# Modulation chunks moved between stages, and the residual stream kept in SBUF across the layer boundary

### Which function is being tuned?

```python
s_l, s_c = jax.nn.silu(c), jax.nn.silu(c_ctx)
for i in range(DEPTH):
    m_l = jnp.split((s_l @ w_mod[i] + b_mod[i])[:, None, :], 6, axis=-1)
    m_c = jnp.split(s_c @ w_mod[i] + b_mod[i], 6, axis=-1)
    h = concat([modulate(rms_norm(x_c, g_pre_mix[i]), m_c[0], m_c[1]),
                modulate(rms_norm(x_l, g_pre_mix[i]), m_l[0], m_l[1])])
    proj = h @ w_in[i]
    # ... three mixers: attention, RWKV-7, neighbourhood attention
    x_l = x_l + m_l[2] * rms_norm(y_l @ w_out[i], g_post_mix[i])
    h_l = modulate(rms_norm(x_l, g_pre_ffn[i]), m_l[3], m_l[4])
    f_l = ec_moe(h_l, ...)         # 16 experts, each takes its top 64 (latent) and 32 (context) tokens
    x_l = x_l + m_l[5] * rms_norm(f_l, g_post_ffn[i])
    # ... the same for the context tokens in layer 0
```

### Which lines change?

- The gates stage gets a third weight slot for its six chunks, loads three at once and two more as slots come free. Its norm's reciprocals are taken on 24 columns of token sums and spread by matmuls, and the products for `kd` and the exclusive sums change engines.
- The readout stage makes no modulation chunk. Chunks 10 and 11 are made in the routing stage, beside the top-k; the second four expert weight parts are loaded after the normed rows there.
- Chunks 0 to 3 of layer 1 are loaded into the expert weight slots at the end of the last expert, and multiplied and folded in `ffn_out`.
- One region `g.x` of SBUF holds the activations at the layer boundary. `ffn_out` adds on VectorE into it, ScalarE squares each tile behind the add, and the projection takes tiles and sums from there. Before layer 0 the inputs are loaded into `g.x` and squared in the modulation stage. `mix_out` no longer stores the stream; it still reads it.
- The same region also serves as `mixT`, as the routing's normed rows and as buffers of the experts.

```diff
             def _(sync):
                 for k in range(n):
                     m.load(sync, k, 0)
-                    if k < 2:
-                        m.load_rows(sync, k, 0)
+                    m.load_rows(sync, k, 0)
+                for i, (src, tiles) in enumerate(zip(stream_in, (slice(0, NTC), slice(NTC, NT)))):
+                    sync.dma_start(g.x[:, tiles, :], src.rearrange("(t p) n -> p t n", p=P)).then_inc(x_loaded[i], 16)
                 for k in range(n):
                     m.store(sync, k)
-                    if k + 2 < n:
-                        m.load_rows(sync, k + 2, 0)
                 m.wait_stored(sync, n)
...
+                for t in range(NT):
+                    act.wait_ge(x_loaded[int(t >= NTC)], 16)
+                    if t:
+                        act.wait_ge(squared, t)
+                    act.activation(junk[:, :], g.x[:, t, :], ACT.Square, accum_out=g.stats[:, t:t + 1]).then_inc(squared, 1)
...
@@ -333,12 +337,11 @@
 def projection_buffers(g, a):
 
     j = Buffers()
-    j.x, j.stats = a.sb("pj_x", [P, NT, D]), a.sb("pj_stats", [P, 24])
...
@@ -487,9 +490,6 @@
 
             @block.sync
             def _(sync):
-                sync.wait_ge(g.stream_copied, 32)
-                for t in range(NT):
-                    sync.dma_start(j.x[:, t, :], g.stream[t * P:(t + 1) * P, :]).then_inc(j.x_loaded[t], 16)
...
-                       [ns[:, 0, n, :] for n in range(2)], [ns[0:2, 1, n, :] for n in range(2)])
+        third = a.sb("rg_mod_w", [P, KD, MOD_W])
+        m = Modulation(g, "rm", list(range(4, 4 + MOD_N)), 3, 3).buffers(
+            a, [slots[:, 0, :, :], slots[:, 1, :, :], third[:, :, :]], part,
...
+                for k in range(3):
+                    m.load(sync, k, layer)
+                for k in range(3):
+                    m.load_rows(sync, k, layer)
+                m.load(sync, 3, layer)
+                m.load(sync, 4, layer)
                 for k in range(MOD_N):
-                    m.load(sync, k, layer)
-                    m.load_rows(sync, k, layer)
-                    if k >= 1:
-                        m.store(sync, k - 1)
-                m.store(sync, MOD_N - 1)
+                    m.store(sync, k)
+                    if k + 3 < MOD_N:
+                        m.load_rows(sync, k + 3, layer)
+                    if k + 5 < MOD_N:
+                        m.load(sync, k + 5, layer)
...
-                dve.wait_ge(gated, 8)
-                for db in range(4):
-                    way = slice(None) if db < 2 else slice(None, None, -1)
...
+                link(dve.tensor_scalar(inv[:, :], inv[:, :], 1e-12, None, ALU.max))
+                dve.reciprocal(inv[:, :], inv[:, :]).then_inc(inverted, 1)
+                scan(2)
+                dve.wait_ge(spread_out, 1)
+                nkk4 = r.nkk[:, :, :].rearrange("p b (h n) -> p b h n", h=2)
+                dve.scalar_tensor_tensor(nkk4, nkk4, -1.0, spread_z, ALU.mult, ALU.mult).then_inc(normed, 1)
+                scan(3)
...
@@ -1484,15 +1534,6 @@
...
-        w = [g.fm[:, 0:6, :].rearrange("p a b -> p (a b)")[:, 0:KD * MOD_W].rearrange("p (k n) -> p k n", k=KD),
-             a.sb("ro_mod_w", [P, KD, MOD_W])[:, :, :]]
-        m = Modulation(g, a, "rn", [10, 11, 0, 1, 2, 3], w,
-                       g.fm[:, 7:11, :].rearrange("p a b -> p (a b)")[:, 0:2 * MOD_W].rearrange("p (s n) -> p s n", s=2),
-                       [mps[:, :]], [sps[0:2, :, :].rearrange("p a b -> p (a b)")])
...
                 sync.dma_start(g.w_out_sb[:, :, :], at(g.w_out, layer).rearrange("(k p) n -> p k n", p=P)).then_inc(g.w_out_loaded, 16)
-                with sync.If(layer < DEPTH - 1):
-                    for k in range(MOD_HERE, MOD_HERE + MOD_NEXT):
-                        m.load(sync, k, following)
-                        m.load_rows(sync, k, following)
-                        m.store(sync, k - 2)
-                    for k in (MOD_HERE + MOD_NEXT - 2, MOD_HERE + MOD_NEXT - 1):
-                        m.store(sync, k)
-                    m.wait_stored(sync, MOD_HERE + MOD_NEXT)
-                with sync.If(layer == DEPTH - 1):
-                    for k in range(MOD_HERE):
-                        m.store(sync, k)
-                    m.wait_stored(sync, MOD_HERE)
                 sync.wait_ge(mo_rows_loaded, 32)
 
...
@@ -1559,13 +1585,6 @@
...
-                with pe.If(layer < DEPTH - 1):
-                    for k in range(MOD_HERE, MOD_HERE + MOD_NEXT):
-                        m.multiply(pe, k)
...
-
-                def body(n, t):
-                    sync.wait_ge(s.added, n + 1)
...
                 sync.dma_start(f.wr[:, :, :], at(g.w_router, layer).rearrange("(k p) n -> p k n", p=P)).then_inc(s.rows_loaded, 16)
-                tiles(sync, body)
                 sync.wait_ge(s.rows_loaded, 80)
-                sync.wait_ge(s.stored, 16 * nl)
-                with sync.If(layer < DEPTH - 1):
-                    sync.wait_ge(s.stored_ctx, 16 * NTC)
...
@@ -1889,7 +1890,7 @@
     LO, HI = slice(0, NE), slice(32, 32 + NE)
     with ExitStack() as stack:
         a = Scope(nc, stack)
-        hn = a.sb("rt_hn", [P, NT, D])
+        hn = g.x
...
@@ -1919,11 +1925,18 @@
                     sync.dma_start(g.summed[t * P:(t + 1) * P, :], zero[:, :]).then_inc(cleared, 16)
                 for n in range(LEAD):
                     sync.dma_start(f.w_raw[:, n, :, :], lead_part(g, layer, n)).then_inc(f.w_loaded[n], 16)
-                for n in range(LEAD, RAW_SLOTS):
-                    sync.dma_start(f.w_raw[:, n, :, :], expert_part(g, layer, 0, n - LEAD)).then_inc(f.w_loaded[n], 16)
+                for k in range(MOD_HERE):
+                    m.load_rows(sync, k, layer)
                 for t in range(NT):
                     sync.wait_ge(norm.shifted, t + 1)
                     sync.dma_start(g.normed[t * P:(t + 1) * P, :], hn[:, t, :]).then_inc(rows_stored, 16)
+                    if t in (1, 2):
+                        m.load(sync, t - 1, layer)
+                for n in range(LEAD, RAW_SLOTS):
+                    sync.dma_start(f.w_raw[:, n, :, :], expert_part(g, layer, 0, n - LEAD)).then_inc(f.w_loaded[n], 16)
+                for k in range(MOD_HERE):
+                    m.store(sync, k)
+                m.wait_stored(sync, MOD_HERE)
                 sync.wait_ge(cleared, 16 * NT)
                 sync.wait_ge(rows_stored, 16 * NT)
...
@@ -1966,6 +1985,9 @@
                 for t in range(NT):
                     mm = pe.transpose(aps[:, t * P:(t + 1) * P], aff[:, t, :], g.ident)
                 mm.then_inc(aff_turned, 1)
+                for k in range(MOD_HERE):
+                    m.multiply(pe, k)
+                    m.join(pe, k)
                 pe.wait_ge(lists_ready, 1)
...
@@ -2009,11 +2031,11 @@
     with ExitStack() as stack:
...
-        xg = a.sb("ex_xg", [CAP, 2, D])
+        xg = g.x[0:CAP, 0:2, :]
...
@@ -2084,6 +2108,11 @@
                 for u in range(2):
                     for i in steps(u == 1):
                         load(NE - 2 + u, u, i, u == 1)
+                with sync.If(layer < DEPTH - 1):
+                    for k, i in enumerate((1, 3, 9, 11)):
+
+                        low_made(sync, LAST, i, True)
+                        f.next_mod.load(sync, k, following)
...
@@ -2335,51 +2364,84 @@
 def ffn_out(nc, g, f, layer):
...
                     sync.dma_start(y[:, t, :], g.summed[t * P:(t + 1) * P, :]).then_inc(y_loaded[t], 16)
                 for i in (1, 0):
                     load_mod_row(sync, g, gate, 5, i, rows_loaded[i])
                 with sync.If(layer < DEPTH - 1):
-                    store(lambda t: g.stream[t * P:(t + 1) * P, :], order)
+                    for k in range(MOD_AHEAD):
+                        m.load_rows(sync, k, following)
+                    for k in range(MOD_AHEAD):
+                        m.store(sync, k)
+                    store(lambda t: g.stream[t * P:(t + 1) * P, :], order, g.stream_stored)
+                    m.wait_stored(sync, MOD_AHEAD)
                 with sync.If(layer == DEPTH - 1):
-                    store(lambda t: g.out[0, (t - NTC) * P:(t - NTC + 1) * P, :], order[:NT - NTC])
...
+                    t = order[n]
                     act.wait_ge(y_loaded[t], 16)
                     if n:
                         act.wait_ge(s.squared, n)
                     act.activation(junk[:, :], y[:, t, :], ACT.Square, accum_out=st[:, 3, t:t + 1]).then_inc(s.squared, 1)
-                act.wait_ge(s.var, 1)
-                act.activation(st[:, 1, :], st[:, 0, :], ACT.Sqrt).then_inc(s.root, 1)
+
+                def root():
+                    act.wait_ge(s.var, 1)
+                    act.activation(st[:, 1, :], st[:, 0, :], ACT.Sqrt).then_inc(s.root, 1)
+
+                with act.If(layer < DEPTH - 1):
+                    for n in range(NT):
+                        if n in (1, 3, 5):
+                            m.keep(act, n // 2)
```

(186 more changed lines are left out.)

146 lines of the change are left out of this document (73 added, 73 removed).

### What does the profiler show before the change?

One profiled execution on the slowest core, in us unless ns is written; L12 is line 12 of the kernel. 1 busy time (PEld: TensorE's weight loads), 2 busy tenths in 40 slices (PEclk: granted clock), 3 DMA queues, 4 the chain that ended last, 5 costly groups with the idle time before them and its releaser, 6 DMA issues. The chain is left out here.

```text
span 3027.1 us, 55348 instructions
## 1 busy us (share of the span) xinstructions
PE 2472.5 (82%) x23076; PEld 1918.0 (63%) x23076; DVE 1912.4 (63%) x2233; ACT 1347.9 (45%) x1540; POOL 582.3 (19%) x442
## 2 busy tenths in 40 slices
PE   2998877688665999999926997857966599999993
PEld 0997653486354777777716995626845567777772
DVE  1343666564434999899933336765643589998994
ACT  2212544232222767777723115533313267777772
POOL 2111002443231121111022010025421201111102
PEclk7998997799785999999968999978987599999996
DMA  7210003103525999999934100040032599999993
GB/s 265 73 49 25 1 1 109 65 4 115 201 87 220 359 385 379 382 382 381 367 114 154 61 8 25 1 172 3 4 133 110 227 346 383 387 379 379 387 375 122
DMA packets 132612, 576.75 MB, mean 191 GB/s; under 512 B 12528, under 2 KB 35824, under 8 KB 82944
## 3 DMA queue, kind: packets, MB, share of 16 engines
q1 hardware_dynamic: 125232, 548.50, 47.2%
q0 software_dynamic: 7168, 25.17, 3.5%
HBM read 537.88 MB, written 38.90 MB: 191 GB/s over the span
## 5 line engine op out<-in xcount | busy, mean ns | idle before, releaser
L2178 ACT ACTIVATE ff_w_hi<-ff_w_raw 128x2048 fp32r<-128x2048 f32 x376 | 720.1, 1918 | 308.2 <-PE ex_gp L2102 128.5
L2225 DVE TENSOR_TENSOR ff_w_lo<-ff_w_raw,ff_w_hi 128x2048 fp32r<-128x2048 f32 x376 | 835.5, 2285 | 14.8 <-ACT ff_w_hi L2178 14.8
L2247 POOL DMA_INDIRECT summed<-ex_ye,ex_sent x32 | 90.7, 2835 | 917.5 <-issue 683.7
L2096 PE MATMUL ex_up<-ff_w_hi,ex_xe_hi 128*96 128x512 f32 x512 | 203.8, 398 | 5.9 <-ACT ff_w_hi L2178 5.9
L2096 PE MATMUL ex_gp<-ff_w_hi,ex_xe_hi 128*96 128x512 f32 x512 | 205.3, 401 | 3.3 <-DVE ex_xe_lo L2280 3.3
L2096 PE MATMUL ex_yp<-ff_w_hi,ex_hidT_hi 128*96 128x512 f32 x512 | 203.2, 397 | 3.7 <-DVE ex_hidT_lo L2280 3.7
L2097 PE MATMUL ex_gp<-ff_w_hi,ex_xe_lo 128*96 128x512 f32 x512 | 203.1, 397 | 0.0
L2097 PE MATMUL ex_yp<-ff_w_hi,ex_hidT_lo 128*96 128x512 f32 x512 | 203.0, 397 | 0.0
L2097 PE MATMUL ex_up<-ff_w_hi,ex_xe_lo 128*96 128x512 f32 x512 | 201.6, 394 | 0.0
L620 PE MATMUL pj_ps<-pj_w_hi,pj_hT_hi 128*128 128x256 f32 (+1 forms) x576 | 163.7, 284 | 3.4 <-DVE pj_w_lo L545 3.4
L620 PE MATMUL pj_ps<-pj_w_hi,pj_hT_lo 128*128 128x256 f32 (+1 forms) x576 | 162.5, 282 | 0.0
(11 more groups left out here) (336 smaller groups left out, 5578.0 us busy)
## 6 DMA issues: line engine op xcount, KB each, us to landing
ff_w_raw<-w_e_gate SPq DMA_DIRECT2D x128, 1024.0 KB, 6.9
ff_w_raw<-w_e_up SPq DMA_DIRECT2D x128, 1024.0 KB, 10.1
ff_w_raw<-w_e_down SPq DMA_DIRECT2D x128, 1024.0 KB, 8.6
rk_pmh<-w_mod SPq DMA_DIRECT2D x12, 2048.0 KB
pj_w<-w_in SPq DMA_DIRECT2D x20, 1024.0 KB, 5.3
mod_w<-w_mod SPq DMA_DIRECT2D x4, 2048.0 KB, 16.2
fm<-w_mod SPq DMA_DIRECT2D x4, 2048.0 KB, 9.6
ro_mod_w<-w_mod SPq DMA_DIRECT2D x4, 2048.0 KB, 11.3
```

What stands on the lines that cost most here:

```text
L2096: pe.matmul(out[:, half, :], hi(2 * q + i), w_hi[:, i, cols], start=(q == 0 and i == 0), stop=False)
L2178: act.activation(f.w_hi[:, n % HI_SLOTS, :, :], f.w_raw[:, n % RAW_SLOTS, :, :], ACT.Copy).then_inc(s.hi, 1)
L2225: eng.tensor_tensor(f.w_lo[:, n % HI_SLOTS, :, :], f.w_raw[:, n % RAW_SLOTS, :, :], f.w_hi[:, n % HI_SLOTS, :, :].bitcast(F32), ALU.subtra ...
L2247: pool.indirect_dma_start(g.summed[:, :], bass.IndirectOffsetOnAxis(sent[:, u:u + 1], 0), ye[:, u, :], None, compute_op=ALU.add).then_inc( ...
```

### How long did it take before?

| what | value |
|---|---|
| three timed runs | 3024.68, 3032.15, 3034.52 us |
| profiled execution, its own time | 3029.01 us |
| span of the profile | 3027.1 us |
| mean granted TensorE clock | 0.898 of full speed |
| PE busy | 2472.5 us (82%) |
| DVE busy | 1912.4 us (63%) |
| ACT busy | 1347.9 us (45%) |
| POOL busy | 582.3 us (19%) |
| HBM read and written | 537.88 MB, 38.90 MB |

### Did it help?

Run time went down by 2.5%.

The changed kernel takes 2955.10 us (median of four runs, 2950.19 to 2960.95) against 3033.34 us of the kernel before (four runs, 3024.68 to 3039.02). The ratio is 0.9751, with a 95% interval of 0.9728 to 0.9774: 78 us less, 2.5%. The two profiled executions have spans of 3027.1 and 2959.1 us, 68.0 us apart; the profiled execution of the changed kernel (2960.95 us) is the slowest of its four.

What follows compares the result with a forecast made beforehand. Stages were taken to end with their last chain of waits, mostly modulation chunks or a DRAM trip of the activations. 34 + 30 + 11 + 9 + 2 - 4 = 82 us takes 3032 to 2950 us, range 2928 to 2980.

Steps and rivals of the forecast that it cites:

- Gates: Gates stage, both layers: three weight slots, loads ahead and less VectorE work end it 17 us earlier each, 34 us.
- Readout: Readout without chunks: layer 0 gap 16.6 to about 2 us, matmuls some 7, together 22 us; layer 1 8 us.
- Routing: Routing stages: two added chunks, mostly hidden by the top-k but with GpSimd beside VectorE, cost 2 us a layer.
- Layer boundary: Last stage of layer 0 to next norm: squares follow the adds, norm starts near 1590 us, 11 us gained.
- Start: Program start: the first norm's sums, at 61.4 us, stand behind the activations' load and squares; 9 us gained.
- End: End of the program: the output's end gains about 2 us.
- The dropped stores of `mix_out`: End of `mix_out`: it did not wait for these stores, so dropping them gains 0.

### Why was the prediction right, and where its terms were off?

2950 us was forecast, within 2928 to 2980, and 2955.10 us was measured. The main cause of the 78 us is that the modulation chunks no longer hold up the gates and readout stages. The readout has no chunks any more. In the gates stage they still end last, but in layer 0 their last rows are stored at 540.2 instead of 560.2 us, mostly since their weights are loaded ahead. In the profiles the gates went from 77.1 and 74.2 to 57.9 and 58.1 us and the readouts from 70.6 and 54.5 to 46.7 and 46.0 us, together 67.6 us. With two weight slots and the old order of loads put back alone, the gates took 74.0 and 74.2 us, and with the old arithmetic as well 75.4 and 76.9; with the chunks put back into the readout (six in layer 0, two in layer 1), that stage took 70.1 and 53.3 us.

- **Gates, forecast 34 us, measured 35.3.** The step was that the chunks, held apart in pairs by two slots, set the end, and that slots together with less VectorE work give 17 us a layer. The waits of the kernel before in the gates of layer 0 (who waited for whom, us in total, times, longest) name the transfer:

```profile
ACT rk_pmh L172 <- PE rg_ns L157: 29.1, 4, 14.4
PEld rg_ns L157 <- DMA rk_pmh<-w_mod: 22.5, 4, 12.3
PE rg_ns L157 <- DMA rk_pmh<-w_mod: 17.9, 2, 11.3
```

  and in the changed kernel's list the wait for `w_mod` is gone, with ScalarE's wait down to

```profile
ACT rk_pmh L176 <- PE rg_ns L161: 7.0, 5, 2.3
```

  The prediction lumped two causes. The load order with the third slot is the larger, 16.1 us a layer when undone alone. The shorter arithmetic gives 9 us a layer when undone alone, but with two slots 1.4 and 2.6 us: it counts only once the chunks end sooner than VectorE's old work. In the changed kernel they again end last: VectorE's last long instruction ends at 533.1 us, GpSimd's last fold at 539.9. The forecast of 17 us a layer was an estimate without a working-out, and it came out as 19.1 and 16.1. How the 16.1 us split between the third slot and the earlier issues is not known, as they were only undone together.

- **Readout, forecast 22 and 8 us, measured 23.9 and 8.4.** The step was right, that in layer 0 VectorE was done 16.6 us before the next stage opened, and that two chunks stood between the read tiles. The gap went to 2.2 us (forecast about 2), and VectorE was done 9.5 us sooner after the start of the stage (forecast 7). The chunks put back cost 23.4 us in layer 0 and 7.2 in layer 1.

- **Routing, forecast 4 us lost, measured nothing.** Two chunks fit beside the top-k: 61.1 us with them and 61.1 without, in each layer. The mis-sized term was the slowing of VectorE by GpSimd beside it, 2 us a layer. While GpSimd folds (899.7 to 905.8 us) a search of the top-k takes 0.68 us, the same as before the change. By the shapes in the rows the eight best values (48x8, `rt_best`) go in by the short instruction ahead, and the search reads the 48x512 of `rt_work`:

```profile
904.76 0.08 DVE L2016 MATCH_VALUE_LOAD rt_where<-rt_best,rt_work 48x8 f32 x1
904.84 0.68 DVE L2016 FIND_INDEX8 rt_where<-rt_best,rt_work 48x8 uint32<-48x512 f32 x1
```

- **Layer boundary, forecast 11 us, measured 4.9.** This is the step that failed in size: the four chunks beside the last adds were priced too low. With all chunks put back into the readout, and none at the boundary, the way from the start of `ffn_out` to the next norm is 43.6 us instead of 51.0, so they cost 7.4. The forecast had allowed 44.7 us for this way with the chunks in it. Of the 7.4, 4.3 us lie ahead of the adds (16.5 against 12.1 us until the first sums are ready), where ScalarE copies three chunks between its squares, and 3.6 us in the adds (17.6 against 14.1 us), where GpSimd folds beside VectorE; the way from the last add to the norm is 0.5 us shorter with them. The stay in SBUF itself is worth 10.3 us here: with the trip through DRAM put back alone, the way took 61.3 us.

- **Start, forecast 9 us, measured 7.2 at the norm.** The squares vanish from the path, but the norm then waits 4.2 us for its modulation rows. With the trip through DRAM put back alone, 5.9 us of this were lost.

- **End, forecast 2 us, measured 3.7. The dropped stores of `mix_out`, forecast 0,** are at most small: 95.6 to 95.4 us in layer 0; in layer 1 it went from 65.5 to 63.8 us, but a second profile of the kernel before shows 64.5.

By the stages the change gains some 83 us, as was forecast (82). That the two sums lie so close is partly luck: the layer boundary and the start gave 7.9 us less than forecast, the gates, the readouts, routing and the end 9.3 us more. The profiles lie only 68.0 us apart since the stretches between took 17.3 us more at a lower granted clock. The norm-to-gates stretch of layer 0 is part of it, and its 6.3 us are no larger than the 6.6 us between two profiles of the kernel before, or than the 8.9 us between the changed kernel (427.9 us) and the quickest variant that runs this stretch as it does (419.0). Whether the change has any part in the longer RWKV chunks of layer 1 stays open.

### What carries over to other kernels?

Side work in a stage costs what its own chain, with loads and stores, runs past the stage's main work, and what it pushes back in that work's queues: six chunks cost 23 us in one readout and two cost 7 us in the other, two cost nothing beside a top-k that occupies VectorE alone, four cost 7 us beside adds and squares. When a stage has two chains, undo each one alone and both together; a saving on the shorter chain (1 to 3 us here) becomes real (9 us) only when the longer one is cut. Keep data in SBUF where the trip is on the path, and look then for the wait that comes next, here small rows of DRAM that the norm needs.

### What did the runs show of the hardware that was not expected?

The same add of 128x1024 floats takes 1.22 us with GpSimd idle (all chunks back in the readout, none at the boundary), 2.27 us while GpSimd folds two-row tiles (the changed kernel) and 3.24 us while GpSimd adds full tiles (the kernel before). The kernel without folds at the boundary:

```profile
1545.05 1.22 DVE L2458 TENSOR_TENSOR xs<-ff_h,xs 128x1024 f32<-128x1024 f32 x1
```

the changed kernel, during the folds and after the last of them (1528.3 us):

```profile
1523.39 2.27 DVE L2457 TENSOR_TENSOR xs<-ff_h,xs 128x1024 f32<-128x1024 f32 x1
...
1530.55 1.21 DVE L2457 TENSOR_TENSOR xs<-ff_h,xs 128x1024 f32<-128x1024 f32 x1
```

and the kernel before:

```profile
1560.76 3.24 DVE L2399 TENSOR_TENSOR ff_h<-ff_h,fo_y 128x1024 f32<-128x1024 f32 x1
```

The searches of the top-k, which read one tile in SBUF each, did not slow beside folds of the same shape. The Trainium skill, "GPSIMD Engine Reference", section "1. Specifications", says that GpSimd's SBUF interfaces are shared with VectorE and that they contend with VectorE's instructions that have two SBUF inputs or run in a two-port mode. This case's traces agree on both sides: the add with two inputs in SBUF goes from 1.21 to 2.27 us within one kernel, and the search with one keeps 0.68 us.

At the layer boundary ScalarE stands still in the changed kernel for 7.1 us after the last square, in a wait that the profile puts down to nothing but issue, and the variant without chunks there shows 7.5 us. The wait lies where the stage ends and the loop over the layers turns; no run here separates the two or shows what it is made of.

```profile
1545.98 1.28 ACT L270 ACT_TABLE_LOAD   x1 [7.14 <-issue]
```
